# Loading eight query weight tiles earlier, into buffers of an earlier stage

**Profile.** One profiled execution on the slowest core, in us unless ns is written; L12 is line 12 of the kernel. 1 busy time (PEld: TensorE's weight loads), 2 busy tenths in 40 slices (PEclk: granted clock), 3 DMA queues, 4 the chain that ended last, 5 costly groups with the idle time before them and its releaser, 6 DMA issues. The chain is left out here.

```text
span 2174.6 us, 22790 instructions
## 1 busy us (share of the span) xinstructions
PE 1819.3 (84%) x7412; PEld 1150.1 (53%) x7412; DVE 1348.8 (62%) x3105; ACT 845.3 (39%) x2337; POOL 672.3 (31%) x584
## 2 busy tenths in 40 slices
PE   7979887788887788798889787797787778899897
PEld 6958543343333232587764343343232238799797
DVE  6668847657657645584776647757656457466632
ACT  4361343343344333335134333333334347265230
POOL 4000444454454342220025444454444300000420
PEclk9999999999999999898989999999999999899998
DMA  6427999999999999542779999999999954353001
GB/s 238 142 80 290 368 421 421 421 421 421 421 421 418 421 422 419 190 137 86 271 281 411 421 421 421 421 421 422 421 421 422 421 227 146 107 175 118 1 1 49
DMA packets 107687, 660.93 MB, mean 304 GB/s; under 512 B 11952, under 2 KB 13360, under 8 KB 41648
## 3 DMA queue, kind: packets, MB, share of 16 engines
q0 software_dynamic: 73728, 536.90, 59.5%
q1 hardware_dynamic: 33840, 122.56, 15.8%
HBM read 658.37 MB, written 1.05 MB: 303 GB/s over the span
## 5 line engine op out<-in xcount | busy, mean ns | idle before, releaser
L624 PE MATMUL banks<-big 128*128 128x512 f32 x1680 | 810.4, 625 | 207.5 <-ACT big L852 206.7
L1183 DVE SCALAR_TENSOR_TENSOR big<-big 128x1024 bf16<-128x1024 f32 x420 | 509.6, 1225 | 400.7 <-DMA big<-in_experts,big 399.9
L928 POOL DMA_INDIRECT big<-in_experts,big x420 | 471.7, 1123 | 878.9 <-PE banks L624 539.3
L624 PEld LDWEIGHTS banks<-big 128*128 128x128 f32 x1680 | 314.2, 197 | 686.3 <-ACT big L852 367.7
L844 ACT ACTIVATE big<-big 128x1 f32<-128x1 f32 x512 | 102.0, 199 | 555.1 <-DVE big L1183 549.4
L852 ACT ACTIVATE big<-constants,big 128x128 f32<-128x128 f32 x512 | 205.6, 402 | 60.5 <-PE banks L624 14.9
L624 PE MATMUL banks<-expert_rows,big 128*128 128x512 f32 x368 | 174.8, 609 | 28.9 <-ACT big L852 28.8
L1183 DVE SCALAR_TENSOR_TENSOR big<-expert_rows,big 128x1024 bf16<-128x1024 f32 x92 | 112.0, 1225 | 80.1 <-DMA expert_rows<-in_experts,big 80.0
L848 ACT ACTIVATE big<-big 128x1 f32<-128x1 f32 x512 | 150.8, 294 | 17.6
L928 POOL DMA_INDIRECT expert_rows<-in_experts,big x92 | 108.9, 1183 | 124.4 <-PE banks L624 85.6
L1505 PE MATMUL banks<-x_parts,chunk_parts 128*128 128x256 f32 x1056 | 134.6, 287 | 4.7 <-DVE chunk_parts L1495 4.7
(11 more groups left out here) (364 smaller groups left out, 2154.6 us busy)
## 6 DMA issues: line engine op xcount, KB each, us to landing
big<-in_ada SPq DMA_DIRECT2D x48, 512.0 KB, 7.7
weight_ring<-in_w_in SPq DMA_DIRECT2D x40, 512.0 KB, 4.5
weight_ring<-in_gdn_in SPq DMA_DIRECT2D x32, 512.0 KB, 3.4
weight_ring<-in_wq SPq DMA_DIRECT2D x24, 512.0 KB, 7.8
weight_ring<-in_w_out SPq DMA_DIRECT2D x16, 640.0 KB, 4.3
weight_ring<-in_lru_in SPq DMA_DIRECT2D x16, 512.0 KB, 4.2
big<-in_experts,big POOLq DMA_INDIRECT x420, 20.8
expert_rows<-in_wq SPq DMA_DIRECT2D x8, 512.0 KB, 6.5
```

The lines of the kernel that those rows point to most:

```text
L624: last = nc.tensor.matmul(sums_e[tt][:, c * 512:(c + 1) * 512], diag[:, v % NDIAG], rows_e[v % NBUF][:, D + c * 512:D + (c + 1) * 512], st ...
L928: nc.gpsimd.indirect_dma_start(rows_e[v % NBUF], None, d_e, bass.IndirectOffsetOnAxis(ap=expert[:, h, tt, a:a + 1], axis=0)).then_inc(arri ...
L1183: nc.vector.scalar_tensor_tensor(waste[:, v % 2], rows_e[v % NBUF][:, 0:D], 1.0, x_rows[:, tt], ALU.mult, ALU.mult, accum_out=dots[:, v:v ...
```

**Timings so far.**

| what | value |
|---|---|
| time, median of three | 2169.64 us |
| profiled execution, its own time | 2176.74 us |
| its span | 2174.6 us |
| PE, DVE, ACT, POOL busy | 84%, 62%, 39%, 31% of the span |
| DMA read from memory | 658.37 MB, 303 GB/s over the span |
| gathers (software queue) | 536.90 MB |
| SyncE's queue | 122.56 MB |

**Computes.**

```python
def peer_ffn(xn, wq, subkeys, u_tab, v_tab):      # 8 heads, top 16 of 128*128 experts
    q = (xn @ wq).reshape(b, s, 8, 2, 128)        # wq: 1024 x 2048, sixteen 128-column tiles
    sc = jnp.einsum('bshjc,hjkc->bshjk', q, subkeys)
    top_s, top_i = lax.top_k(sc, 16)
    ...                                           # combine the two halves, top 16 again
    idx = i1 * 128 + i2
    g = jax.nn.softmax(best, axis=-1)
    ...
        act = gelu(jnp.einsum('ckd,cd->ck', u_tab[ic], xc))
        return jnp.einsum('ck,ckd->cd', gc * act, v_tab[ic])
```

**Change tried.** Query tiles 8 to 15 leave the ring. They are loaded on SyncE's queue right behind the fourth output tile's load, into a new tensor of 32 KB per partition that takes the addresses of the parts buffers of the input projection (`chunk_parts` and part of `x_parts`), which have been read by then. The ring keeps query tiles 0 to 3. The tensors' order in memory is changed for that, and the waits of TensorE and ScalarE go to two new semaphores.

```diff
 WQ_AHEAD = (4, 5, 6, 7)
-N_RING = N_WQ + 2 * PH - len(WQ_AHEAD)
+WQ_LATE = tuple(range(8, 2 * PH))
+WQ_RING = tuple(m for m in range(2 * PH) if m not in WQ_AHEAD + WQ_LATE)
+N_RING = N_WQ + len(WQ_RING)
...
+    late_at = dict(zip(WQ_LATE, mem_["late"]))
     def query_weights(m):
+        if m in late_at:
+            return late_at[m]
...
-        return N_WQ + m - sum(a < m for a in WQ_AHEAD)
+        return N_WQ + WQ_RING.index(m)
...
                     if n == N_OUT + WSLOTS - 1:
+                        for m in WQ_LATE:
+                            sp.dma_start(query_weights(m), d_wq[l, m]).then_inc(s("late_loaded"), 16)
                         for j in range(ADA_SLOTS):
...
                     if m in WQ_AHEAD:
                         pe.wait_ge(s("ahead_loaded"), 16 * len(WQ_AHEAD))
+                    elif m in WQ_LATE:
+                        pe.wait_ge(s("late_loaded"), 16 * len(WQ_LATE))
...
+                    elif m in WQ_LATE:
+                        act.wait_ge(s("late_used"), WQ_LATE.index(m) + 1)
...
+        m["rows"] = [sb(f"expert_rows{i}", ROW)[:, :] for i in range(2)]
+        with nc.sbuf_tensor("late_queries", [P, len(WQ_LATE) * D], F32) as late:
+            m["late"] = [late[:, i * D:(i + 1) * D] for i in range(len(WQ_LATE))]
+        m["split"] = sb("chunk_parts", SPLITS * 2 * D, F32R)[:, :].rearrange("p (s a c) -> p s a c", s=SPLITS, a=2)
         m["xr"] = sb("x_parts", 2 * KD * T, F32R)[:, :].rearrange("p (a k t) -> p a k t", a=2, k=KD)
-        m["rows"] = [sb(f"expert_rows{i}", ROW)[:, :] for i in range(2)]
-        m["split"] = sb("chunk_parts", SPLITS * 2 * D, F32R)[:, :].rearrange("p (s a c) -> p s a c", s=SPLITS, a=2)
```

More of the change, by code:

```diff
@@ L296, in w_source @@
             return d_w_out[l, n - N_OUT]
-        return d_wq[l, [m for m in range(2 * PH) if m not in WQ_AHEAD][n - N_WQ]]
+        return d_wq[l, WQ_RING[n - N_WQ]]
     cat_sq = proj[:, 0:KMIX]
@@ L590, in query_tile @@
                         last.then_inc(s("ahead_used"), 1)
+                    elif m in WQ_LATE:
+                        last.then_inc(s("late_used"), 1)
                     else:
```

**Forecast.** The prediction took the DMA engines, at 420 to 421 GB/s, to bound the stream of expert rows. Four tiles of 1.25 us a layer gave 2169.6 - 10.0 = 2159.6 us; it predicted 2159.5 us, range 2154 to 2167 us.

**Effect.** Change in run time: -0.54%.

The changed kernel takes 2160.43 us (median of five runs, 2157.27 to 2163.73), against 2170.8 us for the kernel before (median of five, 2169.16 to 2175.45). The ratio is 0.9946 with a 95% interval of 0.9935 to 0.9958, so the change is worth 10.4 us by the medians, and 9 to 14 us by the interval of the ratio.

What follows compares the result with a forecast made beforehand.

Steps and rivals of the forecast that it cites:

- The sum: Both layers' expert-row streams: four query tiles leave the saturated stretch, 5.0 us a layer, 10 us off 2169.6 us.
- The price of a tile: In the saturated stream of expert rows, each 524 KB query tile takes 1.25 us at 421 GB/s.
- The step that counted only four of the eight tiles: At the stream's head, tiles issued around 220 us bring little: row buffers are full, the next gather waits until 251.4 us.
- The step that the loads cost nothing at their new place: Behind the fourth output tile, about 114 us: eight tiles, some 10 us of DMA, cost nothing on the path.
- The way to a slower kernel that the prediction named: Output projection held up some 5 us a layer by late conditioning tiles, about 2177 us; slower overall had chance 0.04.

**Why the prediction was right.**

The main cause is that the stream of expert rows is bound by the DMA engines (421 GB/s, DMA share 1.01, with and without query tiles in it), and that the change took four query tiles of 512 KB a layer out of its saturated part. With those four tiles alone moved, the kernel took 2159.81 us, the whole gain; with the other four alone moved, it took 2171.6 us against 2172.44 us for the kernel before, no gain that can be measured.

- The sum was four tiles x 524 KB / 421 GB/s = 1.25 us, for two layers, 10.0 us. The medians fell by 10.4 us (2170.8 to 2160.4 us; the forecast was 2159.5). That the time itself came within 1 us is partly luck: the forecast started from 2169.64 us, and the kernel before measured 2170.8 and 2172.44 us in more runs. The price of a tile came out a little low: in the trace the stream behind its start became 5.7 and 6.2 us shorter in the two layers, where 5.0 was forecast, though such a difference between two executions is good to about 1 us only; sixteen added loads a layer that nothing reads made it 21.4 and 20.9 us longer, which is 1.30 to 1.34 us each.
- The step that counted only four of the eight tiles was right. The other four, tiles 8 to 11, were issued just before the stream and as it started (211.5 to 223.4 us; the first gather goes out at 221.2). Taking them away only made the DMA engines idle there (share 0.84 instead of 0.98 in 240 to 260 us). Gathers for all eleven row buffers are out by then, and the next one is issued only when TensorE frees the first buffer, at 252.1 us after and 251.4 us before. Had all eight been counted at 1.25 us, the forecast would have been a gain of 20 us, twice what was measured.
- The step that the loads cost nothing at their new place was right within what can be measured. With the eight loads left out altogether (other weights were used for heads 4 to 7) the kernel took 2158.22 us, with a ratio to the kernel before of 0.9909 to 0.9950, against 0.9935 to 0.9958 with them, and the streams started no earlier: 221.2 us without the loads and 220.4 with them in the first layer. The loads run in a stretch that had moved 16 GB/s and now moves 229. A cost of a microsecond or two is not excluded.
- The way to a slower kernel that the prediction named, conditioning tiles that come late behind the eight loads and hold up the output projection, did not occur. The seven conditioning tiles were issued by 149.1 us, and by 149.8 us before the change, since the last of them wait for attention in either kernel; the next tile of the output projection was loaded at 169.65 us, and at 170.32 before.
- One trap of reading: the two profiled executions differ by 19.5 us, nearly twice the medians' difference. Some 7.4 us of it lie in the second layer's stretch between the streams, where TensorE's granted clock was 0.63 and 0.74 in two windows of the kernel before and 0.87 and 0.91 in those of the changed one. That stretch took 246.5 us in the changed kernel, 253.9 us in the kernel before, and 247.5 to 251.6 us in four more kernels with none, four or eight of the loads moved into it, in no order by their number; the medians, not one pair of spans, give the size of the change.

The tiles go through SyncE's queue and the gathers through GpSimd's, and still they take time from each other. The Trainium skill, page "DMA: Bandwidth & Descriptors", section "Rules for kernel authors", says that spreading DMAs over issuing engines does not help bandwidth, since they all run on the same 16 DMA engines; the trace agrees, as sixteen loads a layer on SyncE's queue took 20.9 to 21.4 us from the stream that GpSimd issues.

**What to carry to other kernels.**

Where a stretch is saturated by DMA, every transfer that can be made in an idle stretch before it gains about its bytes over the measured rate, here even though another queue issued it than the stream's own; memory of an earlier stage that has been read is a place for it. Count only the transfers that fall in the part where buffers are refilled as fast as DMA brings them. At the head of this stream, where gathers for all buffers are out before the first buffer is freed, a transfer taken away left idle DMA time and no measurable gain.

**What the runs showed of the hardware.**

A load of 512 KB that was added among the gathers cost 1.30 to 1.34 us (20.9 and 21.4 us for sixteen), some 5 to 8% over 524 KB / 421 GB/s = 1.245 us, though the rate in the stretch stayed at 421 GB/s. Four loads taken out gave 1.29 us each by one comparison (the kernel with these four tiles moved against the one with the other four moved, 5.17 us in both layers) and 1.4 to 1.55 us by another (the changed kernel against the kernel before, 5.7 and 6.2 us). Where the remainder over bytes by rate comes from was not isolated. The stretch between the streams, where TensorE does the projections, varied by up to 7.4 us between executions, from 246.5 to 253.9 us; in the changed kernel and the kernel before the longer one had the lower granted clock in two windows, and whether the clock is the cause was not tested.
